# Second layer of a streaming encoder on eight cores: queries, output projection and up projection computed with the float32 weights as TensorE's stationary operand and 66 tokens as the moving one

## The chip, the cores and the metric

The kernel runs on the eight cores of one Trainium2 chip. Each core computes one chunk of 64 output frames and reads all the weights for itself; no core waits for another. The metric is the device time in microseconds of the slowest core. TensorE's clock has two levels, 1.2 and 2.4 GHz; the profile gives the level that was granted as a share of 2.4 GHz, so 0.50 is the lower one.

## The reference

The model has two layers over 16 learned tokens and 512 frames of 1024 channels. The first layer is a state-space mixer with a gated feed-forward network. The second is attention over a shared K/V (16 heads of 64 channels, 4 K/V heads, a window of two chunks), followed by the same kind of feed-forward network. The part that matters here:

```python
def conv_ffn(h, w_up, conv_w, w_down):
    up = h @ w_up                                  # 1024 -> 2 * 2816
    ...                                            # causal depthwise convolution, width 3
    gate, val = jnp.split(up, 2, axis=-1)
    return (jax.nn.silu(gate) * val) @ w_down      # 2816 -> 1024

def window_sink_attention(hn, k, v, w_q, sinks, w_o):
    q = (hn @ w_q).reshape(bsz, seq_len, N_KV_HEADS, GQ, HEAD_DIM)
    ...
    return jnp.concatenate([o_meta, o_real], axis=1) @ w_o

h = h + window_sink_attention(rms_norm(h, attn_norm[j]), k_sh, v_sh, w_q[j], sinks[j], w_o[j])
h = h + conv_ffn(rms_norm(h, ffn_norm[layer]), ffn_w_up[layer], ffn_conv[layer], ffn_w_down[layer])
```

All of it is float32.

## The kernel before

Every engine has its program written out by hand, with semaphores between them; the order of the code is the order on the engine. The residual stream `h` lies by channel: 128 channels on the partitions, 8 tiles of them (`KD` = 8), tokens along the free axis. In the second layer a core needs `NQ` = 66 tokens: its 64 and the `PAST` = 2 before them, which the convolution of width 3 reads.

Up to the second layer's queries the weights come in slabs that VectorE and ScalarE split into a high and a low part (`w_hi`, `w_lo`, type float32r); TensorE takes them as stationary tiles and streams up to 432 token columns (lines 992 to 996). From the queries on the weights are used as they arrive, in float32, from the `big` buffers: pieces of 1 MB (128 x 2048) that SyncE requests, each into a buffer that TensorE has released (`big_used`). There are 4 for the queries (`w_q`), 4 for the output projection (`w_o`), 22 for the up projection (`w_up1`) and 11 for the down projection (`w_dn1`), and 18 buffers.

For these products the tokens are the stationary side and the weights the moving one. A 1024-channel product has two parts for each tile `k` of input channels: `packed_own` (the matmuls of line 1060) takes the core's 64 tokens and streams 512 weight columns, twice, into the upper and the lower half of TensorE's columns; `packed_past` (line 1068) takes 32 token columns, of which the two past ones count, and streams 256 weight columns four times, into four quarters. The results come out with tokens on the partitions, in bank 6 (own) and 7 (past). Everything behind needs them by channel, so they are copied out of PSUM with their scale, turned by TensorE (`turned`, lines 1075 and 1077) and copied again:

- queries: ScalarE and VectorE copy (`qtok`, `qpast`), TensorE turns, both engines copy into `qt`.
- output projection: `residual_rows` (lines 1164 and 1168) first puts `h` into banks 6 and 7 by matmuls with the identity; the four `output_projection(quad)` add to it, each behind the softmax, the transposes (line 1145) and the product with V (line 1157) of its four heads. ScalarE and VectorE copy the sum (`h1`, `h1_past`), TensorE turns it, VectorE multiplies by the gain into `x1f`.
- up projection: six `piece(j, between)`, five of 512 columns of gate and 512 of value, one of 256 and 256 (`FW`). Piece j goes to banks 0 and 1 or 6 and 7 by turns. Its copy, its turning (after the second `k` of the next piece), its second copy into `u66`, the convolution (ScalarE the first tap, VectorE two more), SiLU and gating run beside the next piece. The scale of the normalisation, `r1`, is one number for each partition, summed by line 1231.

The down projection (line 1256) has the activations of 64 tokens stationary and streams 512 weight columns; its sum starts with `h1` (line 1246). The final normalisation closes the program.

Of the kernel before, what the change touches and what calls it, by code (L numbers as in the profile page):

```python
# [25 lines left out]
P = 128  # L26
# [79 lines left out]
ROWS = P // 4  # L106
# [43 lines left out]
def trunk(nc, par_small, par_keep, par_s5, consts, uraw, h0, dist_in, fin_gain, w_glu, w_up0, w_dn0, w_kv, w_q, w_o,  # L150
# [119 lines left out]
    qtok, qpast = z.put("qtok", D // 2), z.put("qpast", D // 4)  # L270
# [18 lines left out]
    h1, h1_past = z.put("h1", D // 2), z.put("h1_past", D // 4)  # L289
    fold2, fold4 = z.put("fold2", P), z.put("fold4", P)  # L290
# [3 lines left out]
    utok = [z.put(f"utok{n}", 512) for n in range(2)]  # L294
    upast = [z.put(f"upast{n}", 256) for n in range(2)]
# [5 lines left out]
    rq = [stat[:, n:n + 1] for n in (0, 1)]  # L301
    rv = [stat[:, n:n + 1] for n in (2, 3)]
    r1, ssq1 = stat[:, 4:6], stat[:, 6:8]
# [6 lines left out]
    with ctx:  # L310
# [38 lines left out]
        q_copied, qt_full, qt_copied, score_full, score_done, negm_ready, exp_done, p_ready = (  # L349
            sem(n) for n in ("q_copied", "qt_full", "qt_copied", "score_full", "score_done", "negm_ready",  # L350
                             "exp_done", "p_ready"))
        pt_full, pt_copied, ot_full, ot_copied, ssq1_done, r1_full, r1_read, r1_ready, x1_full, x1_done = (
            sem(n) for n in ("pt_full", "pt_copied", "ot_full", "ot_copied", "ssq1_done", "r1_full", "r1_read",
                             "r1_ready", "x1_full", "x1_done"))
        up_copied, past_copied, ut_full, tap1_done, conv1_done, silu1_done, actt_done = (
            sem(n) for n in ("up_copied", "past_copied", "ut_full", "tap1_done", "conv1_done", "silu1_done",
                             "actt_done"))
        sink_ready, past_scaled, fold_ready, h1_copied, h1_past_copied, own_back, past_back = (
            sem(n) for n in ("sink_ready", "past_scaled", "fold_ready", "h1_copied", "h1_past_copied",
                             "own_back", "past_back"))  # L360
# [29 lines left out]
        o1, o1_past = ps[:, 6, :], ps[:, 7, 0:256]  # L390
        up_ps = lambda j: ps[:, 6 * (j % 2), :]
        up_past = lambda j: ps[:, 6 * (j % 2) + 1, 0:256]
        turned_own = lambda bank, q, tiles: ps[:, bank, 0:tiles * P].rearrange("p (m q n) -> p q m n", m=tiles, q=2)[:, q]

        def turned_past(bank, q, tiles):

            per = tiles // 2
            return ps[:, bank, 0:per * P].rearrange("p (i g n) -> p g i n", i=per, g=4)[:, 2 * q:2 * q + 2, :, 0:PAST]
# [1443 lines left out]
```

## Time and profile before

| | us |
|---|---|
| three runs, device time | 465.84, 467.80, 469.42 |
| median | 467.8 |
| the profiled execution, device time | 464.68 |
| its slowest core (6), first to last instruction | 462.9 |
| span of the eight cores | 460.8 to 462.9 |

In the profiled execution TensorE's matmuls are busy for 414.4 us of 462.9 (90%), its weight loads for 328.0 us (71%), VectorE for 319.8 us (69%), ScalarE for 244.6 us (53%), and the chain of work that ended last is TensorE's for 85%. The clock over 40 slices reads `PEclk9975999999999799999999999999995999999999` on the page: it is low in the third and fourth slice, in the fourteenth and in the thirty-first.

A float32 matmul of the program stands in the trace as two records, and each has a weight load of its own (`PEld`); a float32r one stands as one. A duration of a record includes the time through the array, so records that follow each other overlap: the spacing of their starts is what one costs. In `128*64`, the first number is the rows of the array in use and the second the columns, that is the width of the stationary tile; the shape behind it is the moving one.

### The profile page before, as it was taken

The numbers are of one execution on the slowest core, as the hardware profiler recorded it, in microseconds if no ns is written. First come the engines' busy times: TensorE is split into PE (matmuls) and PEld (weight loads), VectorE is DVE, ScalarE is ACT, GpSimd is POOL, SyncE is SP. The second block draws the span as 40 slices with busy tenths as digits, with TensorE's granted clock in tenths as the row PEclk, the third lists the DMA queues.
The fourth block names the chain that finished last, engine by engine and source line by source line (L and its number), as shares of the span: only waits on it lengthen the run. The fifth ranks groups of instructions, "written<-read, shape, count | busy, mean of one in ns | idle before, by whom it ended". The sixth has DMA issues, their size and how long they took to land.

```text
span 462.9 us, 10478 instructions; the slowest of 8 cores (460.8 to 462.9 us)
## 1 busy us (share of the span) xinstructions
PE 414.4 (90%) x4209; PEld 328.0 (71%) x4209; DVE 319.8 (69%) x699; ACT 244.6 (53%) x480; POOL 23.5 (5%) x25
## 2 busy tenths in 40 slices
PE   0835798989996999999999999999978989999995
PEld 0614677779996999999999999998564434444531
DVE  6997899878886799999999957665057213333421
ACT  1595232369656587888888756564035124333320
POOL 2002254200000000000000000000000000000000
PEclk9975999999999799999999999999995999999999
DMA  8910464439984179889897798768819999999200
GB/s 203 335 60 1 92 125 95 94 61 282 353 259 151 50 222 306 261 259 308 253 296 229 237 297 253 220 222 253 299 52 309 341 346 312 318 348 344 110 1 23
DMA packets 30684, 99.32 MB, mean 215 GB/s; under 512 B 3563, under 2 KB 13101, under 8 KB 25261
## 3 DMA queue, kind: packets, MB, share of 16 engines
q1 hardware_dynamic: 29117, 96.07, 67.8%
q10 hardware_dynamic: 1520, 2.58, 1.7%
q8 instruction: 34, 0.56, 0.5%
q14 instruction: 13, 0.11, 0.1%
HBM read 97.40 MB, written 1.25 MB: 213 GB/s over the span
## 4 chain that ended last, share of the span: by engine, by line
PE 85%; DVE 6%; ACT 6%; issue 2%; DMA 1%; ACTq 0%
PE ps L992 30%; PE ps L993 14%; PE ps L1060 12%; PE ps L1068 6%; PE ps L1256 4%; PE ps L903 4%; PE ps L890 3%; PE ps L945 2%; PE ps L917 1%; ACT win L623 1%; PE ps L1075 1%; PE ps L939 1%; PE ps L1031 1%; PE ps L1145 1%; PE ps L1157 1%
## 5 line engine op out<-in xcount | busy, mean ns | idle before, releaser
L1464 DVE TENSOR_TENSOR w_lo<-raw,w_hi 128x1024 fp32r<-128x1024 f32 (+1 forms) x88 | 105.0, 1197 | 24.4 <-ACT w_hi L666 24.1
L992 PE MATMUL ps<-xu,w_hi 128*128 128x424 f32 x352 | 109.6, 375 | 3.4 <-DVE xu L1513 3.4
L666 ACT ACTIVATE w_hi<-raw 128x1024 fp32r<-128x1024 f32 (+1 forms) x88 | 90.9, 1036 | 27.6 <-PE ps L993 27.3
L993 PE MATMUL ps<-xu,w_lo 128*128 128x212 f32 x352 | 92.4, 262 | 0.0
L992 PEld LDWEIGHTS ps<-xu,w_hi 128*128 128x128 f32 x352 | 67.5, 192 | 5.6 <-issue 3.7
L993 PEld LDWEIGHTS ps<-xu,w_lo 128*128 128x128 f32 x352 | 68.4, 194 | 0.0
L992 PE MATMUL ps<-act,w_hi 128*128 128x420 f32 x176 | 53.2, 368 | 0.0
L993 PE MATMUL ps<-act,w_lo 128*128 128x210 f32 x176 | 45.5, 259 | 0.0
L992 PE MATMUL ps<-xg,w_hi 128*128 128x432 f32 x128 | 39.7, 373 | 0.0
L993 PEld LDWEIGHTS ps<-act,w_lo 128*128 128x128 f32 x176 | 33.6, 191 | 0.0
L992 PEld LDWEIGHTS ps<-act,w_hi 128*128 128x128 f32 x176 | 33.0, 188 | 0.5
L993 PE MATMUL ps<-xg,w_lo 128*128 128x216 f32 x128 | 33.4, 261 | 0.0
L890 PE MATMUL ps<-cst,win_t 128*128 128x128 f32 x96 | 16.2, 312 | 16.0 <-ACT win L623 9.7
L890 PEld LDWEIGHTS ps<-cst,win_t 128*128 128x128 f32 x96 | 11.9, 158 | 19.6 <-ACT win L623 6.8
L1693 DVE SCALAR_TENSOR_TENSOR cv<-u,keep,cv 128x64 f32<-128x64 f32 x88 | 18.8, 280 | 9.1 <-ACT cv L842 8.7
L992 PEld LDWEIGHTS ps<-xg,w_hi 128*128 128x128 f32 x128 | 24.0, 188 | 1.3
L993 PEld LDWEIGHTS ps<-xg,w_lo 128*128 128x128 f32 x128 | 24.4, 191 | 0.0
L1743 POOL TENSOR_TENSOR cpow<-lam,c 128x512 f32<-128x512 f32 x18 | 20.0, 1140 | 44.9 <-DVE cpow L1402 23.0
L872 PE MATMUL ps<-usq,cst 128*128 128x272 f32 x32 | 10.6, 508 | 12.9 <-ACT usq L570 12.9
L623 ACT ACTIVATE win<-ps 128x512 f32<-128x512 f32 x24 | 13.5, 596 | 15.6 <-PE ps L890 15.0
L903 PE MATMUL ps<-u,win 128*64 128x67 f32 x512 | 18.2, 234 | 2.7 <-ACT win L623 2.7
L903 PEld LDWEIGHTS ps<-u,win 128*64 128x64 f32 x512 | 17.1, 147 | 4.5 <-ACT win L623 3.7
(314 smaller groups left out, 691.2 us busy)
## 6 DMA issues: line engine op xcount, KB each, us to landing
raw<-w_up SPq DMA_DIRECT2D x44, 512.0 KB, 5.6
raw<-w_glu SPq DMA_DIRECT2D x16, 512.0 KB, 10.6
raw<-w_dn SPq DMA_DIRECT2D x16, 448.0 KB, 5.3
big_act<-w_up SPq DMA_DIRECT2D x7, 1024.0 KB, 12.2
big<-w_up SPq DMA_DIRECT2D x6, 1024.0 KB, 18.6
big_raw<-w_up SPq DMA_DIRECT2D x5, 1024.0 KB, 13.7
big<-w_dn SPq DMA_DIRECT2D x5, 1024.0 KB, 15.7
toep<-kern_scratch SPq DMA_DIRECT2D x64, 64.0 KB, 2.8
```

What stands on the lines that cost most here:

```text
L623: run(win[:, b % NWB, n].rearrange("p q s -> p (q s)"), map_ps[n], ACT.Copy).then_inc(map_copied, 1)
L666: run(w_hi[:, s % NSPL, 0:n], raw_of(s), ACT.Copy).then_inc(hi_done, 1)
L890: ins = tr(map_ps[n][:, q * P:(q + 1) * P], win_t[:, b % 2, n, q].rearrange("p t h -> p (t h)"), ident)
L903: ins = mm(flat[t * S:(t + 1) * S, v_cols(r * PB + q)], win[:, b % NWB, n, q, t * S:(t + 1) * S], u5[:, 2 * (PB * b + q) + t, 0:NV], start ...
L992: mm(acc_of(a, 2 * n), hi, x[:, k, :, :].rearrange("p e n -> p (e n)"), start=start, stop=False)
L993: return mm(acc_of(a, n), lo, x[:, k, 0, 0:n], start=False, stop=stop)
L1060: ins = mm(own[q * CHUNK:(q + 1) * CHUNK, 0:width], x[:, k, PAST:NQ], weights[:, q * width:(q + 1) * width], start=start, stop=stop)
L1068: ins = mm(past[g * ROWS:(g + 1) * ROWS, 0:width // 2], x[:, k, 0:ROWS], weights[:, part], start=start, stop=stop)
L1256: ins = mm(y1[c * CHUNK:(c + 1) * CHUNK, :], actt[:, k, :], big[n % len(big)][:, at:at + 512], start=False, stop=k == KF - 1)
L1464: tt(w_lo[:, s % NSPL, n], raw_of(s)[:, n], f32(w_hi[:, s % NSPL, n]), ALU.subtract).then_inc(lo_done, 1)
L1693: ins = stt(c, u66[:, q, n, t:t + CHUNK], cw[:, 1, t, m:m + 1], c, ALU.mult, ALU.add)
L1743: ins = tt(cpow[:, b % NCP, n], powers(b, part, 1), terms(c0, b, part), ALU.mult)
```

## The change

Queries, output projection and up projection exchange their sides. `by_weights` takes a 128 x 128 tile of the unsplit float32 weights as stationary and streams the 66 tokens of `xq`, `ot` or `x1f`; for each `k` there are eight such matmuls (for a piece of 512), into two banks, four regions of 66 columns in each. The results are by channel at once.

With it go `packed_own`, `packed_past`, `turned`, `residual_rows`, the six small matmuls that bring the queries' scale to token partitions, the copies around the turning and `fold4`. The scales are applied by VectorE while it copies out of PSUM, from a row vector that is the same on all partitions (`rinv`, and `r1`, now 66 columns wide). The residual is added by VectorE (`h1`, by channel). The sum of squares is a sum of eight matmuls of `ones` with the squares `sqx`. The start of the down projection's sum now turns `h1` back, in eight matmuls of 64 token columns.

The core of the diff:

```diff
-            def packed_own(own, x, k, weights, width, start, stop):
-
-                for q in range(2):
-                    ins = mm(own[q * CHUNK:(q + 1) * CHUNK, 0:width], x[:, k, PAST:NQ],
-                             weights[:, q * width:(q + 1) * width], start=start, stop=stop)
-                return ins
-
-            def packed_past(past, x, k, weights, width, start, stop):
-
-                for g in range(4):
-                    part = slice(g * width // 2, (g + 1) * width // 2)
-                    ins = mm(past[g * ROWS:(g + 1) * ROWS, 0:width // 2], x[:, k, 0:ROWS], weights[:, part],
-                             start=start, stop=stop)
-                return ins
+            def by_weights(bank, x, k, weights, width, start, stop):
+
+                tiles = width // P
+                for q in range(2):
+                    for n in (range(tiles)[::-1] if stop else range(tiles)):
+                        at = q * width + n * P
+                        ins = mm(ps[:, bank + q, n * NQ:(n + 1) * NQ], weights[:, at:at + P], x[:, k, :],
+                                 start=start and n == 0, stop=stop and n == 0)
+                return ins
...
             def output_projection(quad):
 
                 pe.wait_ge(ot_copied, quad + 1)
                 n = B_O + quad
                 big_wait(n)
                 for k in range(2 * quad, 2 * quad + 2):
-                    packed_own(o1, ot, k, two_k(n, k), 512, False, k == KD - 1)
-                for k in range(2 * quad, 2 * quad + 2):
-                    ins = packed_past(o1_past, ot, k, two_k(n, k), 512, False, k == KD - 1)
+                    ins = by_weights(O_BANK, ot, k, two_k(n, k), 512, k == 0, k == KD - 1)
                 ins.then_inc(big_used, 1)
...
             def first_scales():
-                pe.wait_ge(fold_ready, 1)
-                pe.wait_ge(ssq1_done, 1)
-                for n, f in enumerate((fold2, fold4)):
-                    ins = mm(r1_ps[:, n:n + 1], f[:, :], ssq1[:, n:n + 1], start=True, stop=True)
+                pe.wait_ge(ssq1_done, 2)
+                for k in range(KD):
+                    ins = mm(r1_ps, ones[:, :], sqx[:, k, :], start=k == 0, stop=k == KD - 1)
                 ins.then_inc(r1_full, 1)
...
-            mm(y1, ident, h1[:, :], start=True, stop=False)
+            for k in range(4):
+                for c in range(2):
+                    mm(y1[c * CHUNK:(c + 1) * CHUNK, k * P:(k + 1) * P], h1[:, 4 * c + k, PAST:NQ], ident,
+                       start=k == 0, stop=False)
...
+            dve.wait_ge(big_used, B_O)
+            at = Q0 - DN0
+            for q in range(2):
+                stt(qt[:, 4 * q:4 * q + 4, :], tiles_ps(Q_BANK + q, 4), HD ** -0.5,
+                    rinv[:, None, at:at + NQ].to_broadcast([P, 4, NQ]), ALU.mult, ALU.mult).then_inc(qt_scaled, 1)
...
+                four = slice(4 * q, 4 * q + 4)
+                tt(h1[:, four, :], tiles_ps(O_BANK + q, 4), h[:, four, Q0:WTOK], ALU.add).then_inc(h1_ready, 1)
+                dve.wait_ge(h1_ready, q + 1)
+                tt(x1f[:, four, :], h1[:, four, :], gain(G_FFN1)[:, four, None].to_broadcast([P, 4, NQ]), ALU.mult
+                   ).then_inc(x1_done, 1)
...
+            def scaled(j):
                 dve.wait_ge(big_used, piece_end(j))
+                if j >= 1:
+                    dve.wait_ge(tap1_done, 2 * j)
                 n = FW[j] // P
                 for q in range(2):
+                    ins = tt(u66[:, q, 0:n, :], tiles_ps(up_bank1(j) + q, n), r1[:, None, :].to_broadcast([P, n, NQ]),
+                             ALU.mult)
+                ins.then_inc(up_scaled, 1)
```

TensorE, before, from the last product with V through the first up piece and the turning that stands inside the second. Names read: what is written, then the stationary and the moving tile in the order of the alphabet; `big_...` are weight buffers, `x1f` and `ot` the tokens; the shape is the output's, `x4` is four in a row.

```order
L1157 MATMUL ps<-pt_162,v_149 64x66 x8
L1060 MATMUL ps<-big_raw1_169,ot_153 64x512 x4
L1068 MATMUL ps<-big_raw1_169,ot_153 32x256 x8
L1075 MATMUL ps<-cst_49,h1_158 128x128 x4
L1077 MATMUL ps<-cst_49,h1_past_159 128x128 x2
L1060 MATMUL ps<-big_raw10_170,x1f_141 64x512 x4
L1231 MATMUL ps<-stat_140,fold2_160 128x1
L1060 MATMUL ps<-big_act0_144,x1f_141 64x512 x4
L1068 MATMUL ps<-big_raw10_170,x1f_141 32x256 x8
L1068 MATMUL ps<-big_act0_144,x1f_141 32x256 x8
L1075 MATMUL ps<-cst_49,utok0_163 128x128 x4
L1077 MATMUL ps<-cst_49,upast0_165 128x128 x2
```

The same place in the changed program:

```order
L1087 MATMUL ps<-pt_158,v_147 64x66 x8
L1018 MATMUL ps<-ot_151,big_raw1_163 128x66 x16
L1018 MATMUL ps<-x1f_139,big_raw10_164 128x66 x16
L1018 MATMUL ps<-x1f_139,big_act0_142 128x66 x16
L1138 MATMUL ps<-sqx_159,ones_50 128x66 x8
L1018 MATMUL ps<-x1f_139,big_act1_143 128x66 x16
```

For each 1 MB of weights twelve matmuls (four of 512 columns, eight of 256) have become sixteen of 66 columns with a stationary tile twice or four times as wide, and the turning is gone.

TensorE between the queries and the first scores, before (`kt` and `qt` are keys and queries, `xkv` and `w_hi`, `w_lo` belong to V; of V's 24 matmuls the last three stand here):

```order
L1116 MATMUL ps<-w_hi,xkv 82x256
L1117 MATMUL ps<-w_hi,xkv 82x256
L1118 MATMUL ps<-w_lo,xkv 82x256
L1075 MATMUL ps<-cst,qtok 128x128 x4
L1077 MATMUL ps<-cst,qpast 128x128 x2
L1164 MATMUL ps<-cst,h 64x128 x8
L1168 MATMUL ps<-cst,h 32x128 x8
L1134 MATMUL ps<-kt,qt 66x210 x4
```

and in the changed program:

```order
L1050 MATMUL ps<-w_hi,xkv 82x256
L1051 MATMUL ps<-w_hi,xkv 82x256
L1052 MATMUL ps<-w_lo,xkv 82x256
L1064 MATMUL ps<-kt,qt 66x210 x4
L1050 MATMUL ps<-w_hi,xkv 128x256
```

The four rows of turning and residual between V's first half and the scores have gone.

## Rows read from the trace of the kernel before

**Rows 1.** The page: the span.

```profile
span 462.9 us, 10478 instructions; the slowest of 8 cores (460.8 to 462.9 us)
```

**Rows 2.** Chain of waits, core 6: start us, length us, engine, tile, line, records.

```profile
322.38 7.02 PE ps L1060 x32
329.40 3.59 PE ps L1068 x64
...
336.84 0.44 PE ps L1075 x4
...
339.10 0.86 PE ps L1134 x8
...
349.85 1.20 PE ps L1157 x16
...
353.72 3.51 PE ps L1060 x8
...
358.23 0.67 PE ps L1157 x16
...
359.53 1.87 PE ps L1060 x8
361.39 1.00 PE ps L1068 x16
...
370.62 0.61 ACT h L814
...
372.73 1.94 PE ps L1060 x8
374.67 0.54 PE ps L1231 x4
...
436.80 1.05 PE ps L1246 x2
...
439.72 0.37 PE ps L1075 x2
...
457.63 0.70 ACT junk L858 x2
```

**Rows 3.** Timeline of TensorE, keys: start us, length us, shapes, records.

```profile
316.70 3.01 PE L1031 MATMUL ps<-sq,ones 128*128 128x210 f32 x16
...
319.88 0.27 PE L994 MATMUL ps<-xkv,w_hi 128*128 128x210 f32 x1
...
322.11 0.28 PE L996 MATMUL ps<-xkv,w_lo 128*128 128x210 f32 x1
```

**Rows 4.** Groups of weight loads, 380 to 463 us: busy us, mean ns of one.

```profile
L1060 PEld LDWEIGHTS ps<-big,x1f 128*64 128x64 f32 x48 | 3.3, 137 | 6.3 <-issue 6.3
...
L1246 PEld LDWEIGHTS ps<-h,cst 128*128 128x128 f32 x2 | 0.3, 188 | 0.2 <-issue 0.2
```

**Rows 5.** Timeline of TensorE, first layer's up projection.

```profile
152.35 0.59 PE L992 MATMUL ps<-xu,w_hi 128*128 128x424 f32 x1
152.74 0.38 PE L993 MATMUL ps<-xu,w_lo 128*128 128x212 f32 x1
...
155.18 0.57 PE L992 MATMUL ps<-xu,w_hi 128*128 128x424 f32 x1
```

**Rows 6.** Busy us of PE, PEld, DVE, ACT, POOL by stretch, granted clock, DMA share, GB/s.

```profile
151.20:153.00 1.80, 1.80 (x7) 1.73 (x8) 1.80 (x7) 1.12 (x3) 0.00 (x0) 0.50 0.00 0
...
343.00:347.00 4.00, 1.77 (x16) 0.96 (x16) 3.80 (x12) 2.24 (x11) 0.00 (x0) 0.97 0.34 129
...
351.00:353.00 2.00, 2.00 (x13) 1.18 (x13) 1.33 (x4) 1.53 (x8) 0.00 (x0) 0.50 1.05 328
353.00:357.00 4.00, 4.00 (x15) 1.26 (x13) 3.53 (x10) 2.27 (x9) 0.00 (x0) 0.50 1.02 305
357.00:360.00 3.00, 3.00 (x46) 1.82 (x46) 0.99 (x4) 0.84 (x5) 0.00 (x0) 1.00 0.95 306
...
372.00:437.00 65.00, 64.41 (x613) 28.26 (x612) 22.91 (x102) 21.95 (x61) 0.00 (x0) 1.00 0.91 309
```

More of the change, by code:

```diff
@@ L293, in trunk @@
     z = Zone(Z_PT, 2 * HEADS * NQ)
-    utok = [z.put(f"utok{n}", 512) for n in range(2)]
-    upast = [z.put(f"upast{n}", 256) for n in range(2)]
+    sqx = z.put("sqx", KD * NQ)[:].rearrange("p (k n) -> p k n", k=KD)
+    r1 = z.put("r1", NQ)
     fgain = z.put("fgain", D // 2)
@@ L1086, in _ @@
                     big_wait(n)
-                packed_own(o1, xq, k, two_k(n, k), 512, k == 0, k == KD - 1)
-            for k in range(KD):
-                n = B_Q + k // 2
-                ins = packed_past(o1_past, xq, k, two_k(n, k), 512, k == 0, k == KD - 1)
+                ins = by_weights(Q_BANK, xq, k, two_k(n, k), 512, k == 0, k == KD - 1)
                 if k % 2 == 1:
@@ L1096, in _ @@
             one = ones[0:1, 0:1]
-            at = Q0 - DN0
-            for q in range(2):
-                mm(col_ps(0, slice(q * CHUNK, (q + 1) * CHUNK)), rinv[0:1, at + PAST:at + NQ], one, start=True, stop=True)
-            for g in range(4):
-                mm(col_ps(1, slice(g * ROWS, (g + 1) * ROWS)), rinv[0:1, at:at + ROWS], one, start=True, stop=True)
             for n, (a, b) in enumerate(VP):
@@ L1158, in product @@
                 ins.then_inc(ot_full, 1)
-            def residual_rows():
-                for k in range(4):
-                    for c in range(2):
-                        mm(o1[c * CHUNK:(c + 1) * CHUNK, k * P:(k + 1) * P], h[:, 4 * c + k, Q0 + PAST:WTOK], ident,
-                           start=k == 0, stop=False)
-                for i in range(2):
-                    for g in range(4):
-                        mm(o1_past[g * ROWS:(g + 1) * ROWS, i * P:(i + 1) * P], h[:, 2 * g + i, Q0:Q0 + ROWS], ident,
-                           start=i == 0, stop=False)
             def output_projection(quad):
@@ L1201, in _, with piece @@
             output_projection(3)
-            pe.wait_ge(h1_copied, 1)
-            pe.wait_ge(h1_past_copied, 1)
-            turned(2, h1, 3, h1_past, 4).then_inc(x1_full, 1)
-            def piece(j, between):
+            def piece(j):
                 w = FW[j]
                 if j >= 2:
-                    pe.wait_ge(up_copied, j - 1)
-                    pe.wait_ge(past_copied, j - 1)
+                    pe.wait_ge(up_scaled, j - 1)
                 per = BIG // (2 * w)
@@ L1591, in _ @@
             ins.then_inc(col_read, 1)
-            dve.wait_ge(col_read, 2)
-            ts(qpast[:, :], o1_past, rq[1], None, ALU.mult).then_inc(past_scaled, 1)
-            dve.wait_ge(qt_full, 1)
-            for q in range(2):
-                ins = copy(past_cols(by_half(qt), q, 4), turned_past(5, q, 4))
-            ins.then_inc(qt_copied, 1)
+            dve.wait_ge(col_read, 1)
             def values_scaled():
```

141 lines of the change are left out of this document (29 added, 112 removed).

## Prediction

> **What bounds the kernel now.** I read the page first: the span of the slowest core is 462.9 us [rows 1], and the execution's own time is 464.7 us, 1.8 us more. Then the chain of waits [rows 2]. From the queries at 322.38 us to the end it is TensorE's, but for the softmax and a few copies: 10.6 us of queries (7.02 + 3.59), the softmax until 353.72, the four output projections until 370.62, a hop of 2.1 us to the first up piece at 372.73, and from there 64.1 us without a gap to 436.80. So what counts is what one record of TensorE costs, and at which clock it runs. The stretches [rows 6] add two things. First, in 372 to 437 TensorE is busy 64.4 of 65 us at the full clock while the DMA engines are 91% busy at 309 GB/s: transfers are close behind, but nobody waits for them. Second, the clock fell during the softmax (0.97 as the mean of 343 to 347, 0.50 from there), stayed at 0.50 until about 357 and came back to 1.00 behind the first output projection.
>
> **The change part by part.** The work of the array: a new matmul streams 66 columns. A float32 record takes two passes over its columns: L1060 streams 512 columns in two column halves side by side, 7.02 us / 32 = 219 ns a record [rows 2], and 2 x 512 / 2.4 GHz / 2 is 213. So a new record streams for 2 x 66 / 2.4 = 55 ns. But each record has its own load of a stationary tile, now 128 columns wide instead of 64 or 32, and no longer one half or quarter beside another.
>
> What a load costs: no row has a float32 tile of 128 columns with a short stream in a long series, so I bound it. A load of 64 columns takes 137 ns and one of 128 takes 188 [rows 4]: 51 ns for 64 columns more, so some 102 ns of pure loading for 128. The keys' float32r matmuls stream 210 columns (88 ns) and start every 111.5 ns (20 spacings between 319.88 and 322.11) [rows 3]: the load sets that spacing, not the stream. Four float32 records with one moving column take 0.54 us, 135 ns each, in L1231 [rows 2]. L1031 streams 175 ns a record, and its sixteen take 3.01 us, at most 188 each [rows 3]: a load lies under the stream before it. The lower bound is 58 ns (stream alone, loads free), the upper one 167 (111.5 + 55, load and stream one after the other). I take 111.5 ns, since it is the nearest steady series.
>
> At the low clock: five pairs of L992 and L993 take 2.83 us, 566 ns a pair [rows 5]. 424 columns at 1.2 GHz are 353 ns; the 213 left are more than the 177 ns that 212 columns stream. So the load costs 213 ns at the low clock; it goes with the clock.
>
> The Trainium skill (TensorE: Matmul & The Clock Gate, The mechanism) has a rule that a weight load overlaps with running matmuls only where its row group is another one. These tiles all fill all rows, so by that rule a record would cost load and stream: 167 ns. L1031's 188 ns at most for 175 of stream disagrees with it, and I go by the row.
>
> Now the sum. A piece of 512 has 8 x 8 matmuls, 128 records; the up projection has 5.5 x 128 = 704, each of the four output projections 32, the queries 128.
>
> - Queries, full clock: 128 x 0.1115 = 14.3 us for 10.6, +3.7. The turning and the residual, from 336.84 to 339.10, go: -2.3. VectorE's two scalings of `qt` lie under V's first half. Net +1.4; the softmax starts later by that and is unchanged.
> - The clock falls in the softmax as before, since TensorE waits there as before. Then TensorE goes through product, scores and transposes at 0.50; in the trace it is busy for all of 351 to 353, and the clock stays at 0.50 [rows 6]. It rose behind 353 to 357, where L1060 streamed 512 columns a record without a break. That stretch now holds records that load for 213 ns and stream for 110. I expect no rise there, nor in the up projection, which is made of the same records.
> - Output projections: 4.5 us for the first (353.72 to 358.23) and 2.9 for each other (1.87 + 1.00) become 32 x 0.213 = 6.8: +2.3 + 3 x 3.9 = +14.1. Products and transposes between them (358.23 to 359.53, 1.3 us, twice, and the last product, 0.67) go at the low clock, at 1.20 / 0.67 = 1.8 times: +2.5. Together +16.6.
> - The hop to the first piece: copies, turning and VectorE's gain took 2.1 us (370.62 to 372.73). Now VectorE adds and multiplies 264 columns, then TensorE starts: about 1.0. -1.1.
> - Up projection with the eight sums of squares (16 records): 720 x 0.213 = 153.4 us for 64.1: +89.3. Scaling, convolution and SiLU have 27 us beside each piece, VectorE was busy 22.9 us in all of 372 to 437 [rows 6]; transfers have more room, too. These edits cost nothing.
> - Down projection: the start of the sum, 1.05 us, at the low clock +1.0; the turning inside it goes (0.5). The 512-column records bring the clock back some 5 us later, half of which is lost: +2.5. Together +3.0.
>
> Sum: 1.4 + 16.6 - 1.1 + 89.3 + 3.0 = +109.2 us, 464.7 + 109.2 = 573.9 us for such an execution. The median of the runs is 3.1 us above the profiled one, so I predict 577 us, with 568 to 592 for this case alone: the upper end adds 14 us for queries that would lose the clock as well.
>
> **The rivals.**
>
> *The clock comes back.* If the records of the output projection lift the clock as L1060's did, everything from there costs 111.5 ns: output projections +1.2 for the first, 3 x (3.55 - 2.87) = +2.0, up projection 720 x 0.1115 = 80.3, +16.2, down projection -0.5. With +1.4 and -1.1 that is +19.2, 484, or 487 against the median. For it: TensorE is never idle there, and in the first layer TensorE was busy for all of 151.2 to 153 at 0.50 [rows 6] and full speed followed. Against it: those were streams of 424 and 212 columns, and behind 351 to 353, just as busy, the clock did not come. The Trainium skill (TensorE: Matmul & The Clock Gate, What's actually happening) says that activity releases the throttle; by that rule, if loads are activity, this is the case that happens, 487 us.
>
> *It comes back part way.* The products and scores between the projections could lift it on some cores and for a while. Each up piece at the full clock saves 13 us of the 577, so anything from 500 to 568.
>
> *Loads are hidden; faster.* If a float32 load of 128 columns were as cheap under a 55 ns stream as L1068's narrow ones, a record would cost 58 ns: up projection 720 x 0.058 = 41.8 us, -22.3; queries -3.2 and -2.3, output projections about -4, hop -1.1, down projection -0.5. That would be -33 us, less what the transfers hold back at 91%: about 440 us. It decides from some 94 ns down: 128 + 128 + 720 = 976 records replace 10.6 + 2.3 + 13.1 + 64.1 + 1.1 + 0.5 = 91.7 us. Against it stand 111.5 and 135 ns.
>
> *No overlap.* 167 ns, and 323 at the low clock: 720 x 0.110 more in the up projection, 14 in the output projections, 7 in the queries, some 677 us. Against it, L1031.
>
> **How the numbers follow.** Low clock to the end of the up projection 0.74, back part way 0.06, clock back 0.12, loads hidden 0.05, no overlap 0.03. The range from 500 to 592 holds the first two, 0.80; its lower end is the part-way case's. The three that are left out are 0.20. A measurement of this kernel tells about 1% from no change. Faster by over 1% is the hidden loads alone, 0.05; within 1% is a record between 89 and 99 ns at a clock that returns, 0.01; slower is the rest, 0.94.
>
> **What would show it.** Right: L1018's records start every 111 ns in the queries and every 213 in the up projection; the granted clock is 0.50 from the softmax until the down projection streams, and about 28 us lie between two pieces; TensorE's wait before the first piece is near 1 us. A clock of 1.00 in the up projection with pieces of 14.3 us is the first rival. A spacing under 90 ns in the queries would make the whole working wrong, one near 167 the last. If the softmax stage kept the clock, the projections would start fast, and the question would be whether they keep it; the queries, which start at the full clock, show that in the same trace.

## The result, and the profile after

The changed kernel takes 573.9 us (median of 5 runs, 572.4 to 593.9) where the kernel before, timed beside it, takes 469.4 (465.8 to 487.0). The ratio is 1.225, with a 95% interval of 1.220 to 1.230. In some executions of either kernel the cores of a die show a lower granted clock and take longer, and every ratio here is of the executions without that. The prediction was 577.0 us, with 500 to 592 as its range.

The page of the changed kernel, its slowest core being core 5. Its span is 108.5 us longer than that of [rows 1]. The matmuls are busy for 521.3 us of it, and the clock over the 40 slices (`PEclk`) is low from slice 26 to slice 38.

```profile
span 571.4 us, 10677 instructions; the slowest of 8 cores (567.9 to 571.4 us)
...
PE 521.3 (91%) x4338; PEld 487.9 (85%) x4338; DVE 320.0 (56%) x688; ACT 234.9 (41%) x462; POOL 24.2 (4%) x25
...
PEclk9959989999799999999999998555555555555589
...
L1571 DVE TENSOR_TENSOR u<-ps,r 128x264 f32<-128x264 f32 (+1 forms) x12 | 4.3, 404 | 106.1 <-PE ps L1018 106.1
```

The chain of waits of the same core (start us, length us, engine, tile, line, records), which answers to [rows 2]. L1018 is `by_weights`: first the queries, then four output projections, then the up projection.

```profile
324.61 14.26 PE ps L1018 x128
...
352.62 1.20 PE ps L1087 x16
...
356.49 6.83 PE ps L1018 x32
...
382.91 7.11 PE ps L1018 x32
390.04 0.45 DVE h L1557
390.51 0.44 DVE x1f L1559
390.99 13.92 PE ps L1018 x64
404.92 3.41 PE ps L1138 x16
408.33 136.53 PE ps L1018 x640
544.86 1.90 PE ps L1146 x16
546.76 19.17 PE ps L1155 x88
566.02 0.70 ACT junk L813 x2
```

Three prices can be read off. A record costs 14.26 us / 128 = 111.4 ns in the queries, 6.83 / 32 = 213 ns in an output projection and 136.53 / 640 = 213.3 ns in the up projection, which lasts 153.9 us in all (390.99 to 544.86) where it took 64.1. The stretches say why the second and third price are nearly twice the first (columns as in [rows 6]):

```profile
344.00:347.00 3.00, 3.00 (x27) 2.48 (x26) 2.67 (x7) 0.96 (x5) 0.00 (x0) 1.00 0.00 0
347.00:351.00 4.00, 0.99 (x10) 0.48 (x8) 3.83 (x11) 2.26 (x11) 0.00 (x0) 1.00 0.56 197
351.00:355.00 4.00, 3.08 (x32) 2.33 (x32) 3.83 (x12) 2.76 (x12) 0.00 (x0) 0.70 0.98 299
355.00:362.00 7.00, 7.00 (x39) 6.65 (x36) 4.08 (x12) 3.42 (x16) 0.00 (x0) 0.50 1.01 307
...
450.00:500.00 50.00, 50.00 (x236) 50.00 (x236) 8.52 (x37) 4.87 (x18) 0.00 (x0) 0.50 0.45 159
...
544.00:548.00 4.00, 4.00 (x27) 2.94 (x28) 2.33 (x10) 1.97 (x6) 0.00 (x0) 0.61 0.00 0
548.00:552.00 4.00, 4.00 (x20) 1.26 (x18) 0.29 (x1) 0.89 (x2) 0.00 (x0) 1.00 0.00 0
```

TensorE idles for 3 of the 4 us from 347 (the softmax is VectorE's), the clock falls behind that, and then stays at 0.50 for 190 us in which TensorE is idle for little more than the hop of 1 us. On core 5 it is back at 547.1, 2.3 us after the down projection's start. In these 2.3 us TensorE turned `h1` (L1146, 128 columns moving, 1.90 us) and ran only 0.4 us of 512-column streams. On the other cores it came back 2 to 5 us after that start: on core 6 as L1146 ended, on core 0 more than 3 us into the 512-column streams. The DMA share of the up projection falls from 0.91 to 0.45: the transfers wait for buffers. VectorE waits 106 us for pieces, at no cost.

### The profile page after: what moved, and what is told of

Read it like the earlier page. It is cut to its first block, busy times and chain, and to the rows that moved or that the text cites. A ratio compares the mean times of both kernels' runs of the same rounds, so it can differ in the third digit from the quotient of the medians.

```text
span 571.4 us, 10677 instructions; the slowest of 8 cores (567.9 to 571.4 us)
## 1 busy us (share of the span) xinstructions
PE 521.3 (91%) x4338; PEld 487.9 (85%) x4338; DVE 320.0 (56%) x688; ACT 234.9 (41%) x462; POOL 24.2 (4%) x25
## 4 chain that ended last, share of the span: by engine, by line
PE 88%; DVE 5%; ACT 5%; issue 1%; DMA 1%; ACTq 0%
PE ps L1018 34%; PE ps L947 24%; PE ps L948 11%; PE ps L1155 3%; PE ps L858 3%; PE ps L845 2%; PE ps L900 2%; PE ps L872 1%; ACT win L602 1%; PE ps L1087 1%; PE ps L894 1%; PE ps L1075 1%; PE ps L986 1%; PE ps L1138 1%; DMA small<-par_small 1%
## 5 line engine op out<-in xcount | busy, mean ns | idle before, releaser
L1571 DVE TENSOR_TENSOR u<-ps,r 128x264 f32<-128x264 f32 (+1 forms) x12 | 4.3, 404 | 106.1 <-PE ps L1018 106.1
L798 ACT ACTIVATE cv<-u,keep 128x64 f32<-128x64 f32 x44 | 11.2, 334 | 119.7 <-DVE u L1571 119.7
L1018 PE MATMUL ps<-x1f,big_act 128*128 128x66 f32 x224 | 48.4, 421 | 0.0
L1018 PEld LDWEIGHTS ps<-x1f,big_act 128*128 128x128 f32 x224 | 48.1, 333 | 0.0
L1018 PE MATMUL ps<-x1f,big 128*128 128x66 f32 x192 | 41.2, 421 | 0.0
L1018 PEld LDWEIGHTS ps<-x1f,big 128*128 128x128 f32 x192 | 41.1, 333 | 0.0
L1018 PE MATMUL ps<-x1f,big_raw 128*128 128x66 f32 x160 | 34.8, 421 | 1.0 <-DVE x1f L1559 1.0
L1018 PEld LDWEIGHTS ps<-x1f,big_raw 128*128 128x128 f32 x160 | 34.4, 333 | 1.2 <-DVE x1f L1559 1.2
## 6 DMA issues: line engine op xcount, KB each, us to landing
big<-w_up SPq DMA_DIRECT2D x6, 1024.0 KB, 18.5
```

The source lines that it names most:

```text
L798: ins = run(cv[q][:, n * CHUNK:(n + 1) * CHUNK], u66[:, q, n, PAST:NQ], ACT.Copy, scale=cw[:, 1, PAST, m:m + 1])
L1018: ins = mm(ps[:, bank + q, n * NQ:(n + 1) * NQ], weights[:, at:at + P], x[:, k, :], start=start and n == 0, stop=stop and n == 0)
```

## The experiments

Each ratio is against "before", the kernel before timed in the same job on the same chip. A difference from 573.9 us goes across jobs, in which the kernel before took 467 to 470 us, so it is good to some 3 us. Cores are named where they differ. The fillers of x1, x4, x5 and x6 are matmuls of `ident` with `h` into bank 5, which nobody reads.

### x1: keep the clock through the softmax

```diff
             scores(1)
+            filler(512, 192)
             scores(2)
+            filler(448, 448)
             transposes(0)
+            filler(256)
             product(0)
 ...
             output_projection(3)
+            filler(512)
```

The theory: the low clock is what the softmax left, and the records would keep a full clock. 

> The changed kernel with matmuls of 128 to 512 identity-times-h columns put into TensorE's waits of the softmax and into the hop before the first up piece; they write a free bank that nobody reads. Theory: records that load for 107 ns and stream for 55 do not bring the clock back once it is at 0.50, but they keep it once it is at 1.00, as in the queries. Then the clock reads 1.00 from the queries to the end, L1018-like records start every 111.5 ns, a projection takes 3.6 us, the up projection 80 us instead of 154, and the device time is 478 to 488 us: still some 15 us above the kernel before, which is the price of the load alone. Rival: such records lose the clock wherever they run for long; then it falls within the output or the up projection and the time stays at 560 us or more.

One execution: 570.95 us, which looks like the rival. The spans of the cores say otherwise for seven of eight:

```profile
core 0: 480.3 us, clock 0.973
...
core 7: 569.0 us, clock 0.813
```

Seven cores end at 478.5 to 483.1 us. On core 0 the chain shows the same instructions at the full clock, an output projection in 3.57 us and the up projection's records at 71.47 / 640 = 111.7 ns:

```profile
355.19 3.57 PE ps L1018 x32
...
383.48 71.47 PE ps L1018 x640
```

Core 7 shows the changed kernel's time. It held 1.00 through the softmax, and the clock fell at about 357, some 2 us into the first output projection, among the records themselves:

```profile
355.28 4.99 PE ps L1018 x32
```

There the rival is right, and nothing in the stretches before it tells core 7 from the others (TensorE is busy for 5.70 of the 7 us from 350 on core 7 as on core 0). Two stretches, core 0 and core 7, both with TensorE busy throughout:

```profile
390.00:455.00 65.00, 65.00 (x584) 64.93 (x585) 23.00 (x96) 13.46 (x46) 0.00 (x0) 1.00 0.66 229
```

```profile
357.00:544.00 187.00, 186.61 (x917) 184.60 (x918) 30.11 (x117) 20.32 (x67) 0.00 (x0) 0.50 0.40 135
```

So in the up projection the same records went on at the level that they found, 1.00 or 0.50. x5 asks for all eight cores.

### x5: more of the same filler

```diff
+            filler(512, 192)     behind scores(1)
+            filler(512, 512)     behind scores(2)
+            filler(512)          behind transposes(0), and behind product(0)
+            filler(256)          behind output_projection(0), (1) and (2)
+            filler(512, 512)     behind output_projection(3)
```

> The changed kernel with filler matmuls (identity against h, into bank 5, read by nobody) in every wait of the softmax, behind each output projection and in the hop to the up projection: x1 with 2112 further columns, at 0.85 us for 512 of them about 3.5 us more. In x1 seven cores kept the full clock and ended at 478 to 483 us, one lost it in the softmax and ended at 569. Theory (the low clock of the changed kernel is only what the softmax left it with, and its records hold the clock they find): all eight cores keep 1.00 and the slowest ends at 480 to 490 us, some 85 to 93 us under the changed kernel. Rival (the records themselves lose the clock on some core sooner or later): one core or more stays at 0.50 and the time is 560 us or more.

The ratio is 1.039 (1.035 to 1.043), that is 485 us, as the theory has it. The other three of the six executions took 500.4, 500.6 and 541.6 us. The profiled one is that of 500.4 us: six of its cores ended at 480.8 to 485.1 us, the other two at 498.3 and 498.5. Core 6 began its queries 17 us after core 4 (339.82 against 322.50), so it was late ahead of the change, and from 345 to 485 its clock was 1.00, with 71.47 us for 640 records of the up projection, as on core 0 of x1. There is no trace of the 541.6 us. The clock's part of the loss is therefore 573.9 - 485 = 89 us, and some 92 with the fillers' own cost, estimated at 3.5 us, taken off.

### x6: a burst at the hop, no filler in the softmax

```diff
             output_projection(3)
+            filler(*[512] * 8)
```

> The changed kernel with no filler in the softmax, but eight dense matmuls of 512 columns (into bank 5, read by nobody) between the last output projection and the up projection, where the clock is at 0.50. Theory (dense streaming brings the clock back, as the down projection did 3 us after it began in the changed kernel, and the records keep it once it is back): the burst costs about 8.5 us (3.4 us of it at the low clock), the up projection takes 720 x 111.4 ns = 80.2 us in place of 153.9, the sum is 573.4 + 8.5 - 73.7 - 1.5 = 507 us, expected 500 to 514. Rival A (the records do not keep it): the clock falls again behind the burst and the time is 560 to 590 us. Rival B (the burst is too short to bring it back): 13.7 us are added, 587 us.

The ratio is 1.086 (1.080 to 1.092), 507 us, on the theory's number; it is of two of the four executions, and the other two took 523.0 and 554.4 us. The chain and the stretches of core 3:

```profile
391.56 8.97 PE ps L1102 x16
400.53 7.09 PE ps L1018 x64
...
409.41 71.47 PE ps L1018 x640
```

```profile
384.00:391.00 7.00, 6.61 (x33) 6.54 (x31) 0.30 (x1) 0.00 (x0) 0.00 (x0) 0.50 0.37 142
391.00:400.00 9.00, 9.00 (x19) 4.10 (x19) 1.64 (x4) 2.13 (x3) 0.00 (x0) 0.75 0.34 117
409.00:480.00 71.00, 71.00 (x638) 71.00 (x638) 23.56 (x96) 13.77 (x47) 0.00 (x0) 1.00 0.62 212
```

The clock was back 4 us into the burst. Nine us of work that computes nothing save 67. In 384 to 391 TensorE was nearly as busy as in the burst; what differs is what it did, loads with streams of 66 columns or streams of 512.

### x2: nearly twice the columns

```diff
-                        ins = mm(ps[:, bank + q, n * NQ:(n + 1) * NQ], weights[:, at:at + P], x[:, k, :],
+                        ins = mm(ps[:, bank + q, n * P:n * P + cols], weights[:, at:at + P], moving,
```

`moving` is the same tile and what lies behind it, 128 columns in place of 66 in most records; the results of the additional columns are not read. 

> The changed kernel with 128 moving columns in place of 66 in the queries and the up projection (all k but the last) and in every second k of the output projection: the 62 more are the next tile's tokens, and their results are not read. So nearly twice the work. Theory: a record costs its load (111.5 ns at 1.00) and the second 62 columns go under it (2 x 128 / 2.4 = 107 ns of stream), so the queries take 14.3 to 15 us as before, and with the stream nearly full the clock comes back in the output projection or the first up piece: the up projection takes 81 to 86 us instead of 154, the device time is 485 to 500 us, 75 to 90 us less than with half the work. Rival one: the clock is held down by the loads or by something else than the missing stream; then it stays at 0.50, and the time at 570 to 585 us. Rival two: stream and load add up; then the queries take 20 us or more.

One execution: 490.7 us, the expected range. The chain of core 5, queries and up projection:

```profile
326.43 15.30 PE ps L1021 x128
...
388.67 74.75 PE ps L1021 x640
```

119.5 and 116.8 ns a record (the latter at a mean clock of 0.95): the columns nearly double, the price hardly moves. So at the full clock the load sets the price, as the prediction assumed. And here the clock came back at about 361, in the first output projection, which took 5.44 us (the next two took 3.57). Only every second `k` of an output projection has 128 columns. Up to the rise lie the sixteen records of the first `k`, which have them (at 0.50 that is 213 ns of stream in a record of 213 ns), and one or two of the next, with 66. The changed kernel becomes 83 us faster by doing more.

### x8: the up projection alone put back

The up projection is again `packed_own` and `packed_past` with 64 or 32 tokens stationary, and is turned; queries and output projection stay with stationary weights. The scale `r1` is applied after the turning:

```diff
-                by_weights(up_bank1(j), x1f, k, weights(k), w, k == 0, k == KD - 1)
+                packed_own(up_ps(j), x1f, k, weights(k), w, k == 0, k == KD - 1)
```

> The changed kernel with its up projection alone put back: 64 tokens stationary and 512 weight columns moving, results by token, turned by transposes; queries and output projection stay with stationary weights. Theory (each part has its own price): from the queries' start to the up projection's start the changed kernel took 66.4 us on its slowest core and the kernel before 52.3, so 14.1 us are added; the dense packed matmuls bring the clock back within some 3 to 10 us, which adds 2 to 5 us; expected 482 to 489 us against 468 of before. Rival A (the low clock stays for the up projection in this form too): over 510 us. Rival B (queries and output projection cost less than their chain says, since transfers bound the stage anyway): under 477 us.

The ratio is 1.050 (1.046 to 1.055), 490.8 us, 2 us over the expected range. Core 5's chain has both parts:

```profile
382.10 7.11 PE ps L1042 x32
...
390.18 3.68 PE ps L1049 x8
...
411.39 5.30 PE ps L1049 x24
```

The queries and output projections cost what the changed kernel's chain says (323.79 to 390.18 is 66.4 us). The kernel before takes 50.4 there by [rows 2] (322.38 to 372.73), not the 52.3 of the expectation, so this part is 16.0 us and not 14.1. The first piece took 18.5 us and every other one 11.6 (390.18, 408.72 and 420.28 begin the first three): this core's clock was back only 12 us after the dense matmuls began, with 3.6 us of sums of squares (whole tiles, 66 columns moving) among them; core 0's was back after 3. The first piece is the part that I had put at 2 to 5 us and that was 7. So about 23 us of the loss sit in queries, output projections and what their low clock does to the first piece, and 83 in the up projection.

### x3: each stationary tile in two halves

```diff
-                        ins = mm(ps[:, bank + q, n * NQ:(n + 1) * NQ], weights[:, at:at + P], x[:, k, :],
-                                 start=start and n == 0, stop=stop and n == 0)
+                        for c in range(2):
+                            half = slice(c * CHUNK, (c + 1) * CHUNK)
+                            ins = mm(ps[half, bank + q, n * NQ:(n + 1) * NQ],
+                                     weights[:, at + c * CHUNK:at + (c + 1) * CHUNK], x[:, k, :],
+                                     start=start and n == 0, stop=stop and n == 0)
```

> The changed kernel with each stationary tile of 128 weight columns cut into two of 64, one in the lower and one in the upper half of TensorE's columns, by turns. Twice the records, the same result. Theory: the load is what a record of 128 columns pays, and loads into different column halves go side by side, as L903 of the kernel before shows with 29.5 ns a record for 64 stationary and 67 moving columns. Then a pair of halves costs 59 ns in place of 111.5, the stream is full and the clock comes back: queries 7.6 us, a piece 7.6 us (before 11.6), the up projection 42 to 45 us (before 64), the whole 430 to 445 us, 5 to 8% under the kernel before. Rival one: the transfers bind, since 11.6 us a piece kept them 91% busy; then TensorE waits for weights in the up projection and the time is 445 to 460 us. Rival two: two loads of 64 cost as much as one of 128, one after the other; then the time is that of the changed kernel, 570 us.

The ratio is 1.008 (1.005 to 1.011): 473.4 us, 100 us faster than the changed kernel, but neither theory nor rival. The chain of core 5 shows what neither had:

```profile
326.74 7.53 PE ps L1020 x245
334.27 2.79 issue
...
399.76 3.95 PE ps L1020 x128
403.71 3.34 issue
...
435.41 11.82 PE ps L1020 x344
```

A record of half a tile costs 3.95 / 128 = 30.9 ns, under a third of a whole one's 111.4 for half the work. But behind about every 128 records of the up projection TensorE stands for 1.5 to 3.3 us (18.8 us in seven stalls), and no engine and no transfer releases it. 128 records are 256 instructions, and the page's queue of instruction packets brings them in units of 0.69 MB / 42 = 16 KB:

```profile
q8 instruction: 42, 0.69, 0.6%
```

The Trainium skill (Runtime: NRT & Kernel Launch, Instruction fetch mechanics) says that instructions are refilled in blocks of 16 KiB, 256 instructions, and that the fetch is hidden behind their issue. The block agrees with these rows; in this kernel it is not hidden. At 435 us, where the weights' transfers end, the stalls end too. The clock has a part in it as well: behind the hop and behind some of the stalls it was at 0.50 for a few us (from 408 to 410, for one, where 128 records took 5.55 us in place of 3.95). The up projection's 70.4 us (376.83 to 447.23) are 18.8 of stalls, some 45 of records at the prices of the full clock and, by what is left, about 6 of low clock. x7 and x12 ask for the reason of the stalls.

### x7: two transfers under way in place of four

```diff
+                if n >= EARLY + 9:
+                    m = n - 2
+                    sp.wait_ge(big_landed[m % len(big)], 16 * (m // len(big) + 1))
                 load_big(n)
```

> x3 (stationary tiles in two halves) with one edit on the DMA queue: before it issues big transfer n, SyncE waits until transfer n-2 has landed, so that two of 1 MB are under way in place of about four. Theory (the instruction packets, of 16 KB for 256 instructions, wait behind the weights that are already queued): the stalls of 2.8 to 3.3 us at every 256 instructions shrink below 1.5 us, and the time goes from 473.4 to 452 to 465 us. Rival A (instructions come at their own pace, whatever is queued): the stalls stay and the time is 470 to 476 us. Rival B (two transfers under way do not fill the engines): the DMA share falls below 0.9 in the up projection and the weights come late, over 476 us.

The ratio is 1.010 (1.005 to 1.015), 471.6 us: rival A. A transfer of 1 MB now lands 6.5 to 7.4 us after its issue in place of 13.6 to 19.9, so the edit did what it says, but the stalls are as long (12 waits of TensorE's loads for issue, 24.9 us in all and 3.8 the longest, where x3 had 10 and 23.4). How many transfers wait in the queue is not what matters.

### x12: hardly any traffic

```diff
+                cols = slice(0, P if n >= len(big) else BIG)
-                dma(big[n % len(big)][:, :], big_source(n)).then_inc(big_landed[n % len(big)], 16)
+                dma(big[n % len(big)][:, cols], big_source(n)[:, cols]).then_inc(big_landed[n % len(big)], 16)
```

> x3 (every stationary tile in two halves) with only the first 128 of 2048 columns fetched for every big transfer from the 19th on (the later two thirds of the up projection and the down projection use what stands in the buffers, so the result is not the reference's; instructions, their shapes and their waits are the same). Theory (the stalls for instructions are the instruction packets' wait beside the weights' traffic): with the DMA engines all but idle from about 370 us on, 256 instructions come within the 3.95 us that they last, the stalls of 2 to 3.6 us vanish from the up projection, it takes 1408 x 30.9 ns = 43.5 us in place of some 74, and the time goes from 473.4 to 440 to 452 us. Rival (instructions come at a pace of their own, 6.5 to 7.2 us for 256, with or without traffic): 466 to 475 us.

The ratio is 0.938 (0.933 to 0.942), 441.4 us, as the theory has it. The up projection of core 4 has no stall, and the stretch has a DMA share of 0.12:

```profile
377.07 37.52 PE ps L1021 x1280
```

```profile
371.00:415.00 44.00, 43.81 (x1436) 43.67 (x1438) 22.81 (x93) 15.59 (x50) 0.00 (x0) 1.00 0.12 34
```

The stall in the queries, where the weights still come, is there (3.3 us). The result is not the reference's, since of each transfer from the 19th on only a sixteenth is fetched. So it is the traffic itself, and not its depth in the queue, that slows the instruction packets; by which path was not tried.

### x9 and x11: whole and split tiles mixed

A whole tile needs half the instructions of a split one, so a mix might escape both limits. x9 alternates within a `k`, x11 from one `k` to the next:

```diff
+                        parts = (slice(0, CHUNK), slice(CHUNK, P)) if n % 2 else (slice(0, P),)   # x9; x11: k % 2
+                        for half in parts:
+                            ins = mm(ps[half, bank + q, n * NQ:(n + 1) * NQ],
+                                     weights[:, at + half.start:at + half.stop], x[:, k, :],
```

> The changed kernel with every second 128-column stationary tile split into two halves of 64 (lower and upper columns of the array), the others whole. In x3 and x7 a split tile cost 2 x 30.9 = 62 ns and four instructions, and under full DMA load 256 instructions came only every 6.5 to 7.2 us; a whole tile costs 111.4 ns and two instructions. Theory (both limits are real and independent): a pair costs 173 ns and six instructions, so 256 instructions last 7.4 us, the stalls of TensorE for instructions in the up projection all but vanish, the clock is held, the up projection takes about 352 x 0.173 = 61 us, the queries 11.1 us, an output projection 2.8 us; the slowest core ends at 458 to 466 us, level with or up to 2% under the kernel before. Rival A (whole and split tiles side by side lose the overlap, a split one waits for the whole array): some 80 us for the up projection, 478 to 486 us. Rival B (instruction supply is worse than those gaps say): 470 to 476 us, as x3.

The ratio is 1.345 (1.341 to 1.349), 628 us, over 140 us beyond rival A, which had the mechanism. The clock, which both theory and rival A held at 1.00, was at 0.50. The chain, core 6:

```profile
434.38 164.04 PE ps L1020 x960
```

At the low clock, 320 whole records of 213 ns and 640 half ones of 53 (x3 has 54 from 408.5 to 411) would be 102 us. The 62 us over that, on 320 changes of shape, are 0.19 us each. And this mix lost the clock by itself: the queries began at 325.23 at 1.00, and from about 330 it was 0.50, with TensorE busy all the time:

```profile
326.00:354.00 28.00, 28.00 (x183) 21.67 (x182) 0.00 (x0) 0.00 (x0) 0.00 (x0) 0.57 0.38 135
```

x11 keeps the records and makes an eighth of the changes.

> x9 with the same number of whole and split stationary tiles in another order: all eight tiles of an even k whole, all eight of an odd k split, so that the shape changes once per k and not at every tile (44 changes in the up projection in place of 352). In x9 a whole and a split tile together (both passes of the float32 matmul, six records) took 1.025 us at the low clock, where 2 x 213 + 4 x 53 = 638 ns were to be expected, so a change of shape cost some 190 ns at the low clock. Theory (the change of shape is what costs: the load cannot run beside a matmul of the other shape): the up projection takes 352 x 111.4 ns + 704 x 30.9 ns = 61 us and 44 changes of 0.1 to 0.2 us, 65 to 70 us; the slowest core ends at 464 to 476 us. Rival (it is not the change but the whole tiles beside split ones in general, or the clock, that costs): over 550 us.

Core 0, and core 2, in the up projection:

```profile
382.91 60.71 PE ps L1020 x960
```

```profile
391.59 81.08 PE ps L1020 x960
```

On core 0, 320 x 111.4 + 640 x 30.9 ns are 55.4 us; the other 5.3 on 40 changes are 0.13 us each at the full clock. The two traces agree at the same clock. At 0.50 (x9, and core 2 of x11 from 395 to 434) the start of a half record lies 351 ns behind that of a whole one, and that of a whole one 246 ns behind that of a half one, where 213 and 54 ns are the spacings without a change. The change of shape is what x9 paid for, beside the clock. Six of the eight cores end at 466.3 to 468.9 us, as expected. Cores 2 and 6 do not (497.9 and 481.3 us). Core 2 had come back to 1.00 at 371, waited for 1 us in the hop, and lost the clock at about 381, 2.4 us into the up projection. It stayed at 0.50 until 435.8. The four executions scatter from 499.7 to 530.5 us, so no ratio is given.

### x10: halves for queries and output projection, up projection as before

> x8 (up projection by token as before, queries and output projection with stationary weights) with the stationary tiles of queries and output projection all in two halves of 64. Theory (the prices of x3 and x8 add): the queries go from 14.3 to 7.5 us and a stall of 2 to 3 us, each of the four output projections from 6.8 to about 2.0 us, the clock comes back sooner; x8's 490.9 us less about 5, 19 and up to 7 is 460 to 467 us, against 467 of before. Rival A (the stage from queries to hop is held by the softmax and by instruction supply, so that little of it is gained): 470 to 480 us. Rival B (transfers bound the up projection, so an earlier start of it gives nothing): the same time as before within 0.5%, with TensorE waiting for weights in the up projection.

The edit is x8's and x3's together. The ratio is 1.005 (1.002 to 1.008), that is 468.8 us, 2 us over the expected range. The chain of core 7:

```profile
322.64 7.32 PE ps L1044 x245
329.96 3.82 issue
...
374.33 3.68 PE ps L1052 x8
```

Queries to hop take 51.7 us (50.4 before): the stalls for instructions, 3.8 us here and 2.6 behind the third projection, take back what the halves save, and behind both the clock is at 0.50: V's first half takes 5.4 us where it took 3.0, and the up projection begins at the low clock, which costs its first piece 3 us. That is rival A's mechanism, some 1 us under its range. Rival B's time came as well, but not its mechanism, since no wait for weights appears.

### x4: the clock held in the kernel before

The fillers of x1's softmax in the kernel before, where the clock falls too [rows 6]. 

> The kernel before with the same filling matmuls in its three waits of the softmax, and nothing else. Theory: the clock stays at 1.00 there, so what ran at 0.50 behind the softmax (product 1.20 to 0.67 us, scores 1.60 to 0.86, transposes 1.07 to 0.63, first output projection 4.5 to 2.9) comes 3 to 4 us sooner: ratio 0.990 to 0.994. Rival: the fillers only move the wait, or the chain through VectorE takes it up: ratio 0.998 to 1.003.

The ratio is 0.999 (0.997 to 1.001), the rival's number, but not by the rival's mechanism: the clock did hold, and on core 2 queries to hop took 47.6 us in place of 50.4. Yet cores of both dies had stretches at 0.81 in the up projection of this execution. Core 1, two pieces of the same work:

```profile
375.79 5.30 PE ps L1060 x24
...
387.72 6.46 PE ps L1060 x24
```

```profile
386.00:400.00 14.00, 14.00 (x104) 5.35 (x102) 4.55 (x20) 5.00 (x12) 0.00 (x0) 0.81 0.98 336
```

Its up projection took 69.4 us where core 2's took 64.1. Whether the fillers brought these stretches is not shown: the only trace of the kernel before has 1.00 there on all eight cores, but it is of another job, and in the job of x4 the kernel before had cores with a mean clock down to 0.942, where its trace has 0.959 to 0.972. The Trainium skill (TensorE: Matmul & The Clock Gate, Seeing it yourself) speaks of a current limit that gives 13/16 of the clock when three or more cores of a die run dense matmuls; 0.81 agrees. That it takes the whole die does not: cores 2 and 3 stayed at 1.00 there, beside cores 0 and 1.

No version that was run is faster than the kernel before with the reference's result.

## Why the prediction was right, and where it missed

The result is on the prediction's side, inside its range and inside its likeliest case, 0.5% under the point. Term by term against the profiled executions (462.9 and 571.4 us):

| term | predicted us | measured us |
|---|---|---|
| work ahead of the queries | 0 | +2.2 (324.61 against 322.38) |
| queries to the first output projection | +1.4 | +0.5 (31.88 against 31.34) |
| output projections and hop | +15.5 | +15.5 (34.50 against 19.01) |
| up projection | +89.3 | +89.8 (153.87 against 64.07) |
| down projection | +3.0 | +0.3 (21.16 against 20.83) |
| sum | +109.2 | +108.5 (0.1 in the tail) |

**The price of a record.** 111.5 ns was taken from a series of another type (L994's float32r) and 111.4 came; 213 at the low clock came as 213.3. x2 shows that the reason was right as well: the load is the price, the stream hides under it. This ends the rivals "loads are hidden" (58 ns) and "no overlap" (167). By the rule of the Trainium skill (TensorE: Matmul & The Clock Gate, The mechanism) loads overlap only with another row group; here all tiles fill all rows, and 111.4 ns for a load of 102 and a stream of 55 disagrees with it. The same section also lets a load run ahead when it goes to the background weight buffer, and with that the 111.4 ns agree.

**The clock.** It fell in the softmax and did not come back, as predicted, and x1 and x5 (485 us) against 573.9 show its price, x6 that it could be had back for 9 us. The rival "the clock comes back" gave 487, and x5 and x2 measure nearly that case at 485 and 491: the mechanism was priced rightly and did not occur. By the rule of the Trainium skill (TensorE: Matmul & The Clock Gate, What's actually happening) activity releases the throttle. With 512 columns moving (x6) and with 128 (x2) the trace agrees; in 190 us of records with 66, TensorE busy all but 1.4 us, the clock did not rise.

**What missed.** The down projection's term was mis-sized: the clock was to come back "some 5 us later" for 2.5 us. On the slowest core it was back after 2.3 us, of which 1.9 were the start of the sum, so that the 512-column records lost next to nothing; on cores 0, 2 and 4 it took some 5 us, and they lost about 1.4. The queries' net was 0.9 us too high: it left out the small matmuls for the scale that the change takes away (0.4 us, L1099 and L1101), and the first transposes of the softmax still ran at the full clock (0.71 us where they took 1.16 before). Ahead of the queries, in code that the change leaves alone, this execution was 2.2 us later, which the sum had not. These nearly cancel, which is luck. The 3.1 us that were added for the median had no counterpart: the median and the profiled execution of the changed kernel differ by 0.5.

**What the prediction did not see** is that the records can keep a full clock as well as a low one. It wrote "I expect no rise", which is right, but it asked only whether they would keep it, as a question for the trace. With x1, x5 and x6 the loss divides: 573.9 - 485, some 89 to 92 us, is the clock, and the rest, 14 to 17, is what the change costs at the full clock: the dearer loads of 128-column tiles, less the turning and the copies that went. The change would have lost in either case.

## What to carry to other kernels

With few moving columns, count loads, not streams: a 128-column float32 tile costs 111 ns a record with 66 columns moving and 117 to 120 with 128, and each of two halves side by side 31. Before a long run of such records, look at the clock that it starts with; it may keep that one to its end, though it does not always, and a few us of dense matmuls in front can be worth many times their length. And when records get short, count instructions too, and keep tiles of one shape together.

## What was not expected of the hardware

- Records of a whole tile with 66 columns did not raise the clock in 190 us at 0.50, and did not lose it in some 100 us at 1.00 on seven cores of x1, with TensorE busy in both. But records did lose it elsewhere: on core 7 of x1 2 us into the first output projection, on core 2 of x11 2.4 us behind the hop, and in the queries of x9 some 5 us after they began, with no idle time near. What makes them lose it stays open.
- Instructions can be the bound: under a DMA share near 1.0, 256 of them (16 KB) came only every 7.1 us in x3 (six times between 389.67 and 432.34), with 12 us of records unbroken once the transfers had ended; x12 without the traffic had no stall.
- A change between 128- and 64-column stationary tiles costs 0.13 us at the full clock (x11) and some 0.2 at the low one (x9, core 2 of x11).
- The granted clock has a third reading, 0.81, for some us at a time on some cores of a die (x4, x2).
